# A two-layer decoder trunk on eight cores: a third gate buffer, queries projected five units ahead, and the last transposes behind output tile 0

### What does this kernel compute?

```python
h = x * (1 + scale) + shift
q, k, v, z = split(h @ w_in)                  # 2048 | 256 | 256 | 2048 columns
s = q @ k.T / 8 + alibi bias                  # each block of 128 queries sees its own and the previous 128 keys
p = exp(s - m);  denom = sum(p) + exp(sink - m)
out = (p / denom) @ v * silu(z)
y = out @ w_out                               # 2048 -> 1024
x = LayerNorm(alpha * x + (1 + gate) * y)
```

### What was edited?

Five edits, all around mixer 1:

1. `szo` gets a third buffer (at 95 KB of the arena); units use buffer V % 3, and ACT's tanh of unit V waits for `dve_o(V-3)` in place of `dve_o(V-2)`.
2. In units 0 to 58 the query piece is the one for unit V+5 in place of V+4. One piece, `pe_q1(0, 1, 0)`, is projected ahead of unit 0, and ACT copies it ahead of the bias tables of octet 0.
3. At the end PE computes `pe_pv(3, 15)` ahead of `pe_t1(62)`.
4. Output tile 0 comes ahead of `pe_t1(63)`, and the loop over output tiles starts at tile 1.
5. DVE follows: `dve_den(63)` comes ahead of `dve_t1(62)`, and `dve_t1(63)` comes after the LayerNorm of tile 0.

```diff
-        szo = [f32v(16 + 2 * i, 512) for i in range(2)]
+        szo = [f32v(k, 512) for k in (16, 18, 95)]
...
-                if V < 60:
-                    pe_q1((V + 4) // 16, ((V + 4) // 4) % 4, V % 4)
+                if V < 59:
+                    pe_q1((V + 5) // 16, ((V + 5) // 4) % 4, (V + 5) % 4)
                 if V >= 2:
                     pe_t1(V - 2)
                 if V >= 1:
                     pe_pv((V - 1) // 16, (V - 1) % 16)
+
+            pe_pv(3, 15)
             pe_t1(62)
-            pe_pv(3, 15)
+            pe_out(1, 0)
             pe_t1(63)
...
+            pe_q1(0, 1, 0)
             pe_mixer1()
-            for tt in range(16):
+            for tt in range(1, 16):
                 pe_out(1, tt)
...
-                if V >= 2:
-                    act.wait_ge(on1_ok, V - 1)
-                act.activation(szo[V % 2], banks[4 + V % 2], AF.Tanh, scale=0.5).then_inc(t1_ok, 1)
+                if V >= 3:
+                    act.wait_ge(on1_ok, V - 2)
+                act.activation(szo[V % 3], banks[4 + V % 2], AF.Tanh, scale=0.5).then_inc(t1_ok, 1)
...
             for i in range(4):
                 act_q1(0, 0, i)
+            act_q1(0, 1, 0)
             act_mixer1()
...
             dve_o(62)
+            dve_den(63)
             dve_t1(62)
-            dve_den(63)
             dve_o(63)
-            dve_t1(63)
...
             for tt in range(16):
                 dve_norm(1, tt)
+                if tt == 0:
+                    dve_t1(63)
```

More of the change, by code:

```diff
@@ L354, in pool_w @@
             pool.wait_ge(rd_ok, V + 1)
-            s3 = szo[V % 2].rearrange("p (h d) -> p h d", d=64)
+            s3 = szo[V % 3].rearrange("p (h d) -> p h d", d=64)
             pool.tensor_tensor(s3, s3, den[V % 2][:, :].unsqueeze(2).to_broadcast([128, 8, 64]), ALU.mult).then_inc(wd_ok, 1)
@@ L1053, in act_mixer1 @@
                 act.wait_ge(z1_ps, V + 1)
-                if V >= 2:
-                    act.wait_ge(on1_ok, V - 1)
-                act.activation(szo[V % 2], banks[4 + V % 2], AF.Tanh, scale=0.5).then_inc(t1_ok, 1)
+                if V >= 3:
+                    act.wait_ge(on1_ok, V - 2)
+                act.activation(szo[V % 3], banks[4 + V % 2], AF.Tanh, scale=0.5).then_inc(t1_ok, 1)
                 act_p(V, 1)
-                if V < 60:
-                    act_q1((V + 4) // 16, ((V + 4) // 4) % 4, V % 4)
+                if V < 59:
+                    act_q1((V + 5) // 16, ((V + 5) // 4) % 4, (V + 5) % 4)
                 if o < 3 and V % 2 == 0:
@@ L1280, in dve_o @@
             dve.tensor_tensor(otm[V % 2].rearrange("p (a i d) -> p a i d", i=4, d=64), nv[:, :, :, 0:64],
-                              szo[V % 2].rearrange("p (a i d) -> p a i d", i=4, d=64), ALU.mult).then_inc(on1_ok, 1)
+                              szo[V % 3].rearrange("p (a i d) -> p a i d", i=4, d=64), ALU.mult).then_inc(on1_ok, 1)
         def dve_den(V):
@@ L1319, in dve_mixer1 @@
                 dve.wait_ge(t1_ok, V + 1)
-                dve.scalar_tensor_tensor(szo[V % 2], szo[V % 2], 1.0, banks[4 + V % 2], ALU.add, ALU.mult).then_inc(sz1_ok, 1)
+                dve.scalar_tensor_tensor(szo[V % 3], szo[V % 3], 1.0, banks[4 + V % 2], ALU.add, ALU.mult).then_inc(sz1_ok, 1)
                 dve_p(V, 1)
```

### What did one profiled run look like?

The page is one execution under the profiler, slowest core; times in us unless marked ns, Lnnn a source line. Parts: engine busy times, 40 slices in busy tenths (PEclk is TensorE's granted clock), DMA queues, the critical chain, the costliest instruction groups (busy, mean ns, idle before and its releaser), DMA issues.

```text
span 1312.9 us, 29215 instructions; the slowest of 8 cores (1301.3 to 1312.9 us)
## 1 busy us (share of the span) xinstructions
PE 1174.8 (89%) x9320; PEld 656.0 (50%) x9320; DVE 856.4 (65%) x1488; ACT 719.3 (55%) x1231; POOL 665.2 (51%) x520
## 2 busy tenths in 40 slices
PE   0279999999999999999689999999999999969995
PEld 0136656666666666665535546444444444434442
DVE  0137777777777877777637764476767676765775
ACT  1256767777777677777316554555555555531222
POOL 1025776777766677777737763122212122113877
PEclk9989999999999999999879999999999999998998
DMA  8914444443330122132445551131212103020453
GB/s 180 248 53 66 66 66 66 66 65 60 50 53 17 21 34 34 34 50 34 82 127 161 150 173 48 29 69 33 39 28 39 28 8 74 1 81 17 160 156 117
DMA packets 21604, 94.66 MB, mean 72 GB/s; under 512 B 3280, under 2 KB 3536, under 8 KB 17744
## 3 DMA queue, kind: packets, MB, share of 16 engines
q0 software_dynamic: 9792, 47.32, 22.0%
q1 hardware_dynamic: 11664, 45.48, 10.4%
HBM read 123.33 MB, written 16.78 MB: 107 GB/s over the span
## 4 chain that ended last, share of the span: by engine, by line
PE 55%; ACT 11%; DVE 10%; issue 10%; DMA 8%; POOL 5%; ACTq 0%; DVEq 0%; POOLq 0%; SPq 0%
PE pair L696 11%; PE pair L518 9%; PE pair L505 7%; ACT sb_arena L1044 7%; PE pair L544 7%; PE pair L529 7%; DVE sb_arena L1272 3%; DMA sb_oT<-ada_w 3%; DVE sb_arena L1280 3%; DMA sb_arena<-x 3%; ACT sb_arena L1023 2%; PE bank L557 2%; PE bank L599 1%; DMA sb_arena<-hg_w_out 1%; PE pair L781 1%
## 5 line engine op out<-in xcount | busy, mean ns | idle before, releaser
L696 PE MATMUL pair<-sb_arena,sb_oT 128*128 128x512 bf16 x1024 | 230.7, 387 | 3.7 <-DMA sb_arena<-hg_w_out 3.7
L356 POOL TENSOR_TENSOR sb_arena<-sb_arena,sb_den 128x512 f32<-128x512 f32 x64 | 66.6, 1040 | 307.0 <-DVE sb_den L1294 307.0
L696 PEld LDWEIGHTS pair<-sb_arena,sb_oT 128*128 128x128 bf16 x1024 | 101.8, 100 | 127.1 <-issue 13.9
L1272 DVE TENSOR_TENSOR sb_arena<-sb_arena 128x1024 bf16<-128x1024 bf16 x124 | 119.4, 963 | 44.5 <-ACT sb_arena L1044 44.5
L201 POOL TENSOR_TENSOR sb_arena<-sb_arena 128x512 f32<-128x512 f32 x64 | 68.0, 1062 | 148.0 <-DVE sb_arena L1119 143.2
L1044 ACT ACTIVATE sb_arena<-pair 128x1024 bf16<-128x1024 f32 x124 | 126.6, 1021 | 17.0 <-PE pair L781 16.2
L518 PE MATMUL pair<-sb_hT,sb_arena 128*128 128x512 bf16 x512 | 124.2, 386 | 7.8 <-ACT sb_arena L870 7.8
L505 PE MATMUL pair<-sb_hT,sb_arena 128*128 128x512 bf16 x512 | 123.9, 386 | 5.1 <-ACT sb_hT L860 3.7
L341 POOL TENSOR_TENSOR sb_arena<-sb_arena 128x1024 f32<-128x1024 f32 x32 | 82.9, 2592 | 89.3 <-ACT sb_arena L1011 89.3
L544 PE MATMUL pair<-sb_arena,sb_hT 128*128 128x128 bf16 x2048 | 124.2, 221 | 0.0
L764 PE MATMUL bank<-sb_arena,sb_hT 128*128 128x512 bf16 x512 | 123.2, 384 | 0.0
(11 more groups left out here) (113 smaller groups left out, 2119.5 us busy)
## 6 DMA issues: line engine op xcount, KB each, us to landing
out<-sb_arena SPq DMA_DIRECT2D x32, 512.0 KB, 3.4
sb_oT<-ada_w POOLq DMA_DIRECT2D x12, 1024.0 KB, 15.1
sb_arena<-sw_w_in POOLq DMA_DIRECT2D x9, 1024.0 KB, 9.4
sb_oT<-xT SPq DMA_DIRECT2D x4, 2048.0 KB, 17.9
sb_arena<-hg_w_fz POOLq DMA_DIRECT2D x16, 512.0 KB, 8.7
sb_arena<-hg_w_qv POOLq DMA_DIRECT2D x16, 512.0 KB, 6.6
sb_arena<-x SPq DMA_DIRECT2D x16, 512.0 KB, 7.7
sb_arena<-out SPq DMA_DIRECT2D x16, 512.0 KB, 5.0
```

The lines of the kernel that those rows point to most:

```text
L696: mm = pe.matmul(banks[(tt % 2) * 2 + nb], oT[:, e, tt * 128:(tt + 1) * 128], w[:, nb * 512:(nb + 1) * 512], start=(e == 0), stop=(e == 15))
L1272: dve.tensor_tensor(p_, p_, Mk[o % 2][:, 1 - b, :, :].rearrange("p h t -> p (h t)"), ALU.mult).then_inc(pm1_ok, 1)
```

### How long did it take before?

| | us |
|---|---|
| median of 3 runs | 1318.11 (1315.37 to 1334.38) |
| the profiled execution | 1313.97 |
| its span, slowest core | 1312.9 |
| spans of the 8 cores | 1301.3 to 1312.9 |
| PE / DVE / ACT / POOL busy share of the span | 89% / 65% / 55% / 51% |

### Faster or slower?

The edit saved 2.5% of the run time.

The kernel became faster: the ratio of the time with the change to the time before is 0.9747, 95% interval 0.9731 to 0.9763. The profiled execution takes 1282.23 us (span 1281.2 us, core 0) against 1313.97 (1312.9, core 1). Two of the four executions, 1306.22 and 1457.64, ran with a lower clock on cores of one die; the ratio leaves them out.

The account below looks back on a forecast made before the run. The prediction took a ring of waits in mixer 1, 5.46 us a unit, as the bound. Start +3.0, units -24.8, end -8.0 and last transposes +0.3 gave -29.5, from 1316.0 to 1286 us; range 1279 to 1299.

Parts of the forecast that it names:

- The ring: Mixer 1 units: tanh, exponential, PE's scores, DVE's product and `dve_o` wait in a circle, 5.46 us a unit against PE's 5.03.
- the end: Scores of unit 59 to output projection: 26.4 us where it was 36.0, less 1.6 kept; gain 8.0, between 4 and 9.6.
- Both edits together make PE the bound: Units 1 to 58: five units ahead alone returns little; with the third gate buffer too, PE's own 5.03 us sets the pace.
- The 10.5 recorded for the copy: Units of mixer 1: PE's first score pair waits 10.5 us in all for query-piece copies; five units ahead removes these waits.
- The start, +3.0: Ahead of unit 1: moved query piece, with bias tables behind its copy, delays unit 1's scores by 3.0 us (1.7 to 4.3).
- Units 2 to 58, -24.8: Forecast for units 1 to 58: 21.9 us of waits removed plus 2.9 for 42 waits; bounds 23.8 and 25.8.
- 0.24 of room for the chain through POOL: Ordinary unit, worst case: transposes can start 3.98 us after the scores, PE reaches them at 4.22, leaving 0.24.
- The loss of 1.6 at the lower clock in unit 62 was kept: Unit 62: scores to scores 3.79 us against 2.16 with PE at 1.2 GHz; this 1.6 loss was assumed to remain.
- The last transposes, +0.3: Output projection: transposes of unit 63 placed between tiles 0 and 1 cost 0.3 us (0.2 to 0.4).
- the POOL chain: Rival, mixer 1 units: late `dve_o` makes PE wait at the transposes; loop gives 12.4, sum -17, about 1299 us; chance 0.11.
- the change without effect: Rival: something else holds units at 5.46 us, only start and end move; sum -0.7, about 1315 us; chance 0.05.
- The clock: Rival, output projection: PE's clock stays down, 0.2 us more per matmul, gain gone after 145, near 1390 us; chance 0.02.

Follow-up runs that it names:

- half the query piece: Changed kernel with 4 of the 8 matmuls of each query piece from unit 0 on left out: units 2 to 59 take 249.92 us in place of 284.21.
- POOL's product twice: Changed kernel with POOL making each unit's product twice, first into a buffer nobody reads any more: units take 5.41 us in place of 5.02; total not used.
- half an output tile in the last four units: Changed kernel, bias tables and a one-column tanh before ACT's fifth copy, output tile 0's first 16 matmuls spread over units 60 to 63: ratio 0.9711.

### Why was the prediction right, and which of its steps were off?

The direction, the range and the main mechanism held. The ring was the tanh's wait for `dve_o`; with the third buffer units fall to PE's own time, 5.02 where 5.03 was forecast, and half the query piece shows that this time is set by PE's work: with less of it the units fall again. The scores of unit 1 came 8.12 after the value projection (forecast 7.9), units 59 to 62 took 17.67 (forecast 17.6), the value product of 63 started at 7.59 (7.6) and the projection at 9.28 (8.8; on six of the eight cores it was 8.85 or 8.86). That the sum, 29.5, lies so near the measured 31.7 is in part luck: unit 1's 1.6, which was not forecast, stands against gains in the loop, at the end and in the projection that came 1.1, 1.0 and 0.8 larger, and 1.1 of the measured difference lies ahead of the change.

These steps were off:

- *"Both edits together make PE the bound"*: the third buffer alone does so in three units of four. The 10.5 recorded for the copy were worth 0.5 without the buffer and 4.0 behind it. With the 0.8 won in units 59 to 62, where unit 59 has no piece any more, that is just the 4.8 that the lead of five cost at the start of the profiled core. The sum came out since the two waits were priced together; priced edit by edit, the prediction would have given the copy too much.
- *The start, +3.0.* To the scores of unit 1 it was 3.2, but the prediction did not ask what PE's longer wait does to its clock: on the slowest core unit 1 took 1.6 longer, with its gate projection at 1.2 GHz. Four cores of the eight show this, and core 2 shows the wait without the fall, so this is a cost on some cores only. No core of the versions with a wait of at most 0.88 there shows it. The table load stood right behind the tables without idle time and took 1.28, the tanh 1.29 after its start. The Trainium skill, "ScalarE: Activation LUTs", What ACT_TABLE_LOAD costs, adds a drain of about 1380 ns to a change of table set; here the trace shows none on the path, so the smaller price was the right one.
- *Units 2 to 58, -24.8*: 25.9. The reckoning from recorded waits and 0.07 for each was 1.1 short; the distance between scores, 5.02 for each ordinary unit, gives it directly.
- *0.24 of room for the chain through POOL*: 1.0 by the experiment. The bound took POOL's old place in the unit; POOL came 0.66 earlier, and DVE's product beside it fell from 1.43 to 0.78.
- *The loss of 1.6 at the lower clock in unit 62 was kept*: it did not come there on any core, units 59 to 62 taking 17.66 or 17.67 on all eight. In the kernel before, too, the slow gate projection had made unit 62 only 0.2 longer than unit 61 (5.67 against 5.45), as the ring hid the rest. So the end gave 9.0 in place of 8.0.
- *The last transposes, +0.3, and an output projection "as long as before"*: the last stage became 0.5 shorter. Tile 0 loses 1.6 to the lower clock (8.5 in place of 6.9), less than the 2.4 that the projection's first matmuls had lost before.

Of the rivals, the POOL chain and the change without effect did not come. The clock did fall, where the output projection starts and on some cores in unit 1, but for one tile and one unit, far from the 145 matmuls from which it would have decided. Why the clock falls on one core in unit 1 and not on another with the same wait stays open.

### What carries over to other kernels?

Add up the ring before counting waits: several recorded waits in one ring are one loss, and taking away one that does not set the ring moves its time into the next, as here, where 0.5 of 10.5 us was won. When a buffer opens a ring, look at once at the list of each engine from which work is pulled forward: a copy put ahead of independent work made ACT idle for 8 us and then late. And what an engine waits for at the end of a loop is room for the next stage's first work, as half an output tile in the last four units showed.

### What did the runs show of the hardware that was not expected?

- PE waited the same 2.33 us ahead of unit 1 on cores 0 and 2 of one execution; on core 0 the 8 matmuls behind it then took 3.43, on core 2 1.90. In the five versions that have this wait and do the whole work of unit 1 (the changed kernel, its repeat, five ahead alone, third buffer and five ahead, POOL's product twice), unit 1 took 6.06 to 6.24 on 20 of 40 cores and 4.56 on the others. In the six versions, the kernel before among them, whose wait there is 0.88 or less, it took 4.56 to 4.64 on all 48.
- POOL's product of 128x512 f32 and DVE's product of 128x1024 bf16 hold each other up, and the one that starts later pays. Alone they take 1.04 and 0.69. With POOL ahead, POOL still took 1.03 to 1.04 and DVE took 1.43 where 0.88 of POOL's product was left, 0.91 where 0.35 was left (POOL's product twice) and 0.78 where 0.23 was left (the changed kernel). With DVE ahead by 0.31, 0.60 of its product was left, and POOL took 1.49. In each of the four the later one took its own time and what was left of the other, less 0.13 to 0.15.
- DVE's product of exponentials took 0.96 on average in units 1 to 58 before and 0.73 after: the ring had put POOL ahead of it in most units.
